# One table set for logarithm and exponential, and the last sum of squares as two products

## The diff under test

ScalarE loads the set `natural_log_exp_and_others` by name at the start, at the start of the norm between the two blocks, behind each Silu of the first mixer's heads, behind the last Silu of each feed-forward, and behind the last Sigmoid of both groups of gates. The logarithm whose result nobody used, at the end of the first mixer, is gone. In the norm at the end, the eighth square isn't added by VectorE: it enters the bank as a second product with ones.

```diff
+        def load_log_and_exp(act):
+
+            act.preload_act_table_set("natural_log_exp_and_others")
+
...
+        def sum_last_squares(pe, stage):
+
+            pe.wait_ge(*x_sum.upto((stage, DC - 2)))
+            pe.matmul(bank_o[:, :], ones[:, :], square_sum[:, :], start=True, stop=False)
+            pe.wait_ge(*x_sq.upto((stage, DC - 1)))
+            pe.matmul(bank_o[:, :], ones[:, :], squares[:, (DC - 1) % 2, :], start=False, stop=True).then_inc(
                 *norm_sum.done(stage))
...
@@ add_to_x
-            add_square(dve, stage, c)
+            if g is not None or c < DC - 1:
+                add_square(dve, stage, c)
...
         def mixer_1_act(act):
+            load_log_and_exp(act)
             act.wait_ge(*shaped.upto("meta_g"))
...
                 act.activation(head_r[:, z, :], head_r[:, z, :], ACT.Silu).then_inc(*func.done(("silu_r", h)))
+                load_log_and_exp(act)
                 act.wait_ge(*mixed.upto(("pool", h)))
...
                 if m == DC - 1:
-
-                    act.activation(warm[:, :], eps_col[:, 0:1], ACT.Ln).then_inc(*func.done("warm"))
                     act.wait_ge(loaded["ident"], 16)
...
         def normalise_between_act(act):
+            load_log_and_exp(act)
...
                     act.activation(silu[:, j % 2, :], gated[:, j % 2, :], ACT.Silu).then_inc(*func.done((stage, j)))
+                    if j == sum(FF_GROUPS) - 1:
+                        load_log_and_exp(act)
                     round_ahead(act, up)
...
             for i in range(DC):
                 sigmoid(i)
+            load_log_and_exp(act)
             round_heads()
...
                 sigmoid(DC + m)
+                if m == DC - 1:
+                    load_log_and_exp(act)
                 round_proj(1, m)
...
-            sum_squares(pe, last)
+            sum_last_squares(pe, last)
```

More of the change, by code:

```diff
@@ L486, in sum_squares @@
             pe.matmul(bank_o[:, :], ones[:, :], square_sum[:, :], start=True, stop=True).then_inc(
+                *norm_sum.done(stage))
+        def sum_last_squares(pe, stage):
[3 more added lines that the diff above has]
+            pe.matmul(bank_o[:, :], ones[:, :], squares[:, (DC - 1) % 2, :], start=False, stop=True).then_inc(
                 *norm_sum.done(stage))
```

## What the kernel has to compute

```python
def rms_norm(x, gain):                       # before every stage, and at the end
    xf = xf * lax.rsqrt(jnp.mean(xf * xf, axis=-1, keepdims=True) + RMS_EPS)
# first mixer
log_a = jax.nn.log_sigmoid(g_lr @ w_gate_up + b_gate) / GATE_NORMALIZER
b = jnp.cumsum(gh, axis=3)
q_t, k_t, k_end = qh * jnp.exp(b), kh * jnp.exp(-b), kh * jnp.exp(b_last - b)
o = o * lax.rsqrt(jnp.mean(o * o, axis=-1, keepdims=True) + EPS) * gla_norm_w
o = o.reshape(B, L, GLA_VDIM) * jax.nn.silu(r)
# second mixer, stick-breaking attention
log_beta = jax.nn.log_sigmoid(z)
log_keep = jnp.where(past, jax.nn.log_sigmoid(-z), 0.0)
w = jnp.where(past, jnp.exp(log_beta + after), 0.0)
# feed-forward
(jax.nn.silu(x @ w_gate) * (x @ w_up)) @ w_down
```

## Baseline

| | before |
|---|---|
| time, median of 3 runs | 2684.88 us (2684.26 to 2685.75) |
| profiled execution | 2684.58 us, span 2682.8 us |
| TensorE (PE) busy | 2568.0 us (96%) |
| VectorE (DVE) busy | 1316.5 us (49%) |
| ScalarE (ACT) busy | 959.9 us (36%) |
| granted TensorE clock, mean | 0.982 |
| one ACT_TABLE_LOAD | 1283 ns |

### One profiled run, no edit

How to read it: one execution, slowest core, us unless ns; L and a number is a source line. 1 busy time by engine, 2 the same in 40 slices (tenths; PEclk the granted TensorE clock), 3 DMA queues, 4 the chain that set the end, 5 groups by cost and what they waited for, 6 DMA issues and landing times.

```text
span 2682.8 us, 31032 instructions
## 1 busy us (share of the span) xinstructions
PE 2568.0 (96%) x12563; PEld 2065.6 (77%) x12563; DVE 1316.5 (49%) x1721; ACT 959.9 (36%) x1278; POOL 201.3 (8%) x155
## 2 busy tenths in 40 slices
PE   6997993999999999999999999999999999999998
PEld 6876772788888877778888888888887776888886
DVE  5455995544445434464343454343543436544444
ACT  5354883322224223543222242222322354322222
POOL 0001113400002400010000000000050001000000
PEclk9998996999999999999999999999999999999999
DMA  4116993222223321132222232222332112222222
GB/s 137 64 55 212 406 394 127 94 95 94 94 85 130 104 80 50 32 116 94 94 95 94 83 106 95 94 94 95 115 109 87 64 34 92 94 95 94 94 93 73
DMA packets 88724, 292.35 MB, mean 109 GB/s; under 512 B 11506, under 2 KB 16514, under 8 KB 88322
## 3 DMA queue, kind: packets, MB, share of 16 engines
q1 hardware_dynamic: 81634, 264.10, 28.3%
q0 software_dynamic: 6368, 24.12, 2.4%
q10 hardware_dynamic: 576, 2.10, 0.2%
HBM read 276.12 MB, written 12.58 MB: 108 GB/s over the span
## 4 chain that ended last, share of the span: by engine, by line
PE 91%; DVE 3%; ACT 2%; DMA 2%; issue 1%; POOL 1%; SPq 0%; POOLq 0%; DVEq 0%; ACTq 0%
PE bank_l L471 79%; PE bank_l L1240 2%; PE bank_s L1240 1%; DVE w_lo L445 1%; PE bank_t L471 1%; ACT w_hi L440 1%; DMA x_slot_tile<-x_rows,token_of 1%; ACT xt_hi_tile L1300 1%; PE bank_t L1831 0%; POOL square_sum L1644 0%; PE bank_s L1813 0%; PE bank_t L985 0%; PE bank_s L1819 0%; PE bank_s L1907 0%; PE bank_s L1892 0%
## 5 line engine op out<-in xcount | busy, mean ns | idle before, releaser
L471 PE MATMUL bank_l<-xg_hi,w_hi 128*128 128x512 f32 (+1 forms) x2184 | 859.0, 393 | 20.3 <-DVE w_lo L445 14.9
L471 PE MATMUL bank_l<-xg_lo,w_hi 128*128 128x512 f32 (+1 forms) x2184 | 855.8, 392 | 0.0
L471 PE MATMUL bank_l<-xg_hi,w_lo 128*128 128x512 f32 (+1 forms) x2184 | 850.8, 390 | 0.0
L445 DVE TENSOR_TENSOR w_lo<-w_raw,w_hi 128x1024 fp32r<-128x1024 f32 (+2 forms) x440 | 521.5, 1186 | 317.3 <-ACT w_hi L440 315.7
L440 ACT ACTIVATE w_hi<-w_raw 128x1024 fp32r<-128x1024 f32 (+2 forms) x440 | 433.6, 987 | 437.3 <-PE bank_l L471 423.8
L471 PEld LDWEIGHTS bank_l<-xg_hi,w_hi 128*128 128x128 f32 x2184 | 412.2, 189 | 122.3 <-DVE w_lo L445 14.9
L471 PEld LDWEIGHTS bank_l<-xg_lo,w_hi 128*128 128x128 f32 x2184 | 411.4, 188 | 92.0 <-issue 2.2
L471 PEld LDWEIGHTS bank_l<-xg_hi,w_lo 128*128 128x128 f32 x2184 | 412.3, 189 | 89.5
L471 PE MATMUL bank_l<-hid_lo_ff,w_hi 128*128 128x512 f32 x704 | 279.8, 397 | 0.0
L471 PE MATMUL bank_l<-hid_hi_ff,w_lo 128*128 128x512 f32 x704 | 279.7, 397 | 0.0
L471 PE MATMUL bank_l<-hid_hi_ff,w_hi 128*128 128x512 f32 x704 | 279.7, 397 | 0.0
(11 more groups left out here) (361 smaller groups left out, 2457.4 us busy)
## 6 DMA issues: line engine op xcount, KB each, us to landing
w_raw<-in_ff_gate SPq DMA_DIRECT2D x88, 512.0 KB, 3.2
w_raw<-in_ff_up SPq DMA_DIRECT2D x88, 512.0 KB, 3.2
expert_raw<-in_experts SPq DMA_DIRECT2D x81, 512.0 KB, 18.9
w_raw<-in_in SPq DMA_DIRECT2D x80, 512.0 KB, 3.2
w_raw<-in_ff_down SPq DMA_DIRECT2D x64, 512.0 KB, 3.2
w_raw<-in_out SPq DMA_DIRECT2D x24, 512.0 KB, 3.2
w_raw<-in_ff_down SPq DMA_DIRECT2D x32, 384.0 KB, 3.0
y_rows<-y_slot_tile POOLq DMA_DIRECT2D x16, 512.0 KB, 7.1
```

Of the source, the lines that this page charges most:

```text
L445: dve.tensor_tensor(lo, panel_memory(i), hi.bitcast(F32), ALU.subtract).then_inc(*panel_lo.done(i))
L471: done = pe.matmul(dst, w[:, c * cols:(c + 1) * cols], moving, start=c == 0 and n == 0, stop=c == kc - 1 and n == 2)
```

## Forecast, written ahead of the run

The prediction took the kernel as bound by TensorE, busy 96% of the span. Its terms, 3.8 + 1.9 + 2.0 = 7.7 us with 0.0 us for the fourth head, gave 2677.2 us; it forecast 2677.5 us, between 2674.0 and 2681.3 us.

## On the chip

The kernel needs nearly the same time, 0.2% less.

| | before | after |
|---|---|---|
| time, median of 17 runs each | 2685.8 us (2684.26 to 2688.14) | 2680.65 us (2675.2 to 2682.98) |
| ratio, 95% interval | | 0.998 (0.9974 to 0.9987) |
| profiled execution | 2684.58 us, span 2682.8 us | 2680.65 us, span 2678.8 us |
| ScalarE busy | 959.9 us | 923.0 us |
| table loads | 56 | 27 |

A forecast was written before the change was run, and what follows sets the result against it.

The forecast's parts named there:

- the decay gates: First mixer's decay gates: without three table loads of 1.28 us in a row, TensorE's waits shrink by 3.8 us.
- the fourth head: First mixer's fourth head: a load less before its exponential, a load more behind its Silu, 0.0 us together.
- the norm between the blocks: Root between the blocks: two loads on its chain, 2.56 us, but TensorE waits only 1.9 us, so 1.9 us gained.
- The end: End of kernel: load ahead of last exponential (1.28 us) and last addition (0.69 us) leave the path, 2.0 us.
- an early lead swallowed by the experts: Expert stage: gather may land no sooner, swallowing the early 3.8 us; alone 2681 us, no change (within 0.2%: 0.28).
- The loads that were priced at nothing: Loads in stick-breaking part, heads and ahead of a feed-forward's root: no TensorE wait shown behind most, counted as nothing.

## Review

### Why the prediction held in time, and where its steps did not

The forecast was 2677.5 us, with 2674.0 to 2681.3 us as the range and faster by over 0.2% as the likeliest outcome (0.69), from a sum of 7.7 us. The change took 2680.65 us for 2685.8 us: 5.15 us, ratio 0.998 (0.9974 to 0.9987). The time lies near the upper end of the range, and by the medians the gain is 0.19%, just short of the likeliest outcome. That the range held is in part luck: of four terms, the decay gates gave more than they were priced at in three of five profiled executions, and the fourth head and the norm between the blocks less.

**The main cause: the loads in the decay gates.** The prediction gave 3.8 us to three table loads of 1.28 us that stood one after the other on TensorE's path, between the exponentials and logarithms of the first mixer's decay gates. It is so. With one line of the change, the joint set loaded at the start and everything else as before, the kernel took 2680.55 us for 2685.44 us (ratio 0.9982, 0.9973 to 0.9991), which is as much as the whole change gives. In the traces ScalarE took 9.4 us from the start of the gates' first absolute value to the end of the second exponential (31.55 to 40.97 us) before the change, and 5.6 us (32.62 to 38.20 us) after it. The line also spares loads around the first norm's root, which gave nothing: the gates' input came 16.7 us behind the first product in both.

The waits did not fall as the prediction counted them, though. TensorE's wait for the values went from 3.0 us to 0.2 us, and a wait of 0.8 us for the keys went, which the prediction hadn't named. The 1.1 us wait at the next transposes, from which it took what the 3.0 us did not give, stayed at 1.1 us.

The term left out the clock. Before the change, 6.8 us at half clock followed the wait for the values (granted clock 0.90 over 50 to 84 us); with the load at the start alone, and in the whole change, there was none (1.00). From the first product to the first step of the carried state, these two kernels took 6.0 us and 6.2 us less than the kernel before. That isn't fixed: in two other executions without the loads TensorE waited 1.7 us for the values and then had 3.4 us at half clock (0.95), and the gain over the same stretch was 3.4 us and 3.7 us. A wait of TensorE was priced as its own length, and it can cost a half clock behind it as well.

**The step that failed: the fourth head counted as 0.0 us.** In the fourth head's turn, the prediction set a load removed (ahead of the exponential of the third head's root) against a load added (behind the fourth Silu). The one removed was worth nothing: VectorE takes up the exponential's result only behind its sums over windows, which wait for GpSimd, and the masked copy of the scores. Before the change that copy started at 155.86 us, 0.5 us behind the exponential's end at 155.38 us; after it, at 150.63 us, with the exponential done at 148.86 us, 1.8 us ahead. The loads spared in the fourth head's own root come behind the wait in question. So the added load stood there alone, and TensorE waited 3.3 us for the square in place of 1.9 us. With the load at the start and the heads' loads behind the Silu, the wait was 3.3 us and the kernel took 2682.45 us, 1.9 us above the load at the start alone; with just the fourth head's load moved behind the square, the wait was 1.9 us and the changed kernel took 2678.03 us for 2685.44 us, by the medians 2.6 us under the change and by the ratios (0.9975 and 0.998) 1.3 us. The traces show 1.4 us of longer wait. The timed differences have its sign but lie within intervals that overlap. Whether more than the 1.4 us is lost stays open: the profiled execution of the change had 6.8 us at half clock behind this wait, but the one with the start's and the heads' loads had the same wait and 3.4 us.

**The norm between the blocks: mechanism right, size too large.** The prediction took off the whole wait of 1.9 us for the first bank of the feed-forward. That wait was what TensorE had left over because its clock came back early in that one execution, 2.9 us behind the start of the sum of squares. In three other executions with the same ScalarE chain it came back 5.2 us, 5.8 us and 6.2 us behind, the waits were 0.8 us, 0.6 us and 0.4 us, and the whole part took 10.9 us in all four. With the load in place four kernels took 0.7 us (the change) to 1.8 us less for it; the load at this norm alone gave 0.8 us in its trace, and in time 2683.82 us for 2685.44 us (ratio 0.9994, 0.9985 to 1.0003). The Trainium skill ("TensorE: Matmul & The Clock Gate", Part 1, on the HAM clock gate) says that the point of transition varies from run to run by some 0.5 us to each side, with where the first matmul falls. The traces agree that it varies, but by more: 2.9 to 6.2 us behind the same instruction.

**The end: as counted.** 1.28 us for the load ahead of the last exponential and 0.7 us for the addition, 2.0 us; the trace with the change at the end alone has 12.5 us from the last pass of the last panel to the end, where it was 14.5 us. The timed runs (ratio 0.9996, 0.9987 to 1.0005) fit but would not show it alone. The Trainium skill ("ScalarE: Activation LUTs", on table sets) has one load in place of two for a logarithm followed by an exponential with this set; the trace agrees, with no load between the two. The same page, under "What ACT_TABLE_LOAD costs", states 1283 ns for the load and some 1380 ns more of drain at a switch. The first the trace shows to the nanosecond; the second it does not: before the change, the last logarithm ended at 2672.77 us, the load ran from 2672.79 us to 2674.07 us and the exponential began at 2674.08 us, so a load on the path was 1.3 us, not 2.66 us.

**The rival that fell: an early lead swallowed by the experts.** The lead of the kernel with the load at the start alone was 5.9 us behind the decay gates, 6.1 us behind the gather of the second expert tile, and 5.4 us at the end. The gather moves along with what precedes it.

The pieces add up roughly: 4.9 us (start) + 1.6 us (between the blocks) + 1.5 us (end) - 1.9 us (heads) = 6.1 us by the medians, beside the measured 5.15 us, with intervals of some 2.4 us to each side. The loads that were priced at nothing, in the stick-breaking part and ahead of the other norms, were not tried one by one; in the stick-breaking part and the gates, TensorE's waits are within 0.2 us of each other in the two traces.

### What to carry to other kernels

A table load costs only where the engine that bounds the kernel waits behind it: 29 loads fewer, 37 us of ScalarE, gave 5 us, and with only the three of the decay gates gone from TensorE's path the kernel was already 4.9 us faster. Read their worth from the bounding engine's list of waits, and put a load that must come back into a stretch where nobody waits for the engine, not right behind the function that threw the set out. When a removed item is set against an added one, follow both to the instruction that waits: an item of the same length elsewhere in the chain may have been hidden by an engine that works in program order. A wait of TensorE next to a stretch at half clock is no fixed number: look at the granted clock of the stretch before pricing it.

### What the runs showed of the hardware

A half clock behind a short wait was a cost of its own, and its length varied. Behind the 3.0 us wait for the values, two of three profiled executions had 6.8 us at a granted clock of half the full speed (1.2 in place of 2.4 GHz; 0.90 over 50 to 84 us); the third had 3.4 us there (0.95). With the wait at 0.2 us, all three had none (1.00). The other two executions without the loads in the decay gates waited 1.7 us and had 3.4 us (0.95). These two had had the full clock earlier, over 28 to 40 us, where the three with the wait of 0.2 us had 0.86:

```profile
28.00:40.00 12.00, 11.97 (x75) 10.78 (x74) 5.38 (x10) 4.82 (x7) 0.00 (x0) 0.86 0.13 44
```

```profile
28.00:40.00 12.00, 11.97 (x88) 10.78 (x87) 5.35 (x10) 4.83 (x7) 0.00 (x0) 1.00 0.13 44
```

The first row is of the change, the second of the change with the fourth head's load moved. Behind the wait, from the transposes of the first values to the first step of the carried state, the same work took 26.1 us in the three executions without a half clock, 27.4 us to 27.7 us in the three with 3.4 us of it and 28.6 us in the two with 6.8 us. So 6.8 us at half clock cost 2.5 us on top of the wait itself.
